# State-space scan over pairs of chunks: VectorE forms the pair inputs, GpSimd fills in the states between them

**Trace summary.** How to read it: one execution, slowest core, us unless ns; L and a number is a source line. 1 busy time by engine, 2 the same in 40 slices (tenths; PEclk the granted TensorE clock), 3 DMA queues, 4 the chain that set the end, 5 groups by cost and what they waited for, 6 DMA issues and landing times.

```text
span 1061.4 us, 18156 instructions; the slowest of 8 cores (1045.5 to 1061.4 us)
## 1 busy us (share of the span) xinstructions
PE 773.3 (73%) x5720; PEld 439.8 (41%) x5720; DVE 493.6 (46%) x769; ACT 386.7 (36%) x710; POOL 498.7 (47%) x928
## 2 busy tenths in 40 slices
PE   1257679049878677967865668903999989898995
PEld 0134346034544454544543446401564444343442
DVE  2267770971578647855773332500115434333342
ACT  2255645133346546644664422400143212112120
POOL 1744047778777777777777777774000000000000
PEclk9977989559989899888987766955579999999999
DMA  9585145451533315214409920000063022040503
GB/s 191 65 173 124 36 58 90 47 50 65 140 51 56 90 17 85 42 56 70 66 2 157 206 59 18 1 0 1 1 206 112 1 68 91 22 138 1 159 1 120
DMA packets 112174, 77.87 MB, mean 73 GB/s; under 512 B 91128, under 2 KB 100560, under 8 KB 110288
## 3 DMA queue, kind: packets, MB, share of 16 engines
q1 hardware_dynamic: 80848, 58.73, 20.6%
q0 software_dynamic: 30704, 17.83, 13.8%
q10 hardware_dynamic: 528, 0.15, 0.1%
HBM read 79.59 MB, written 29.34 MB: 103 GB/s over the span
## 4 chain that ended last, share of the span: by engine, by line
POOL 41%; PE 30%; issue 19%; DVE 3%; ACT 3%; DMA 2%; POOLq 1%; DVEq 0%; ACTq 0%; SPq 0%
PE ps L294 30%; POOL PRD L452 12%; POOL SUM L452 11%; POOL NEWR L452 9%; POOL SCG L452 4%; POOL wa_d L437 1%; POOL CAre L452 1%; POOL NCAim L452 1%; DMA out<-xres 1%; DMA WA<-w_in 1%; ACT junk L912 1%; DVE xnb L1123 1%; DVE rp L1117 1%; DVE qn L1117 0%; DVE nst L1135 0%
## 5 line engine op out<-in xcount | busy, mean ns | idle before, releaser
L294 PE MATMUL ps<-WA,xnT 128*128 128x512 bf16 (+1 forms) x1024 | 174.2, 333 | 69.4 <-DMA WA<-w_in 19.4
L294 PEld LDWEIGHTS ps<-WA,xnT 128*128 128x128 bf16 x1024 | 87.3, 109 | 144.0 <-issue 103.3
L452 POOL TENSOR_TENSOR PRD<-M,NEWR 128x128 f32<-128x128 f32 x255 | 122.5, 480 | 31.7 <-POOL NEWR L452 0.4
L452 POOL TENSOR_TENSOR SUM<-PRD,SX 128x64 f32<-128x64 f32 x256 | 111.4, 435 | 37.2 <-POOL PRD L452 0.9
L294 PE MATMUL ps<-xnT,wg 128*128 128x512 bf16 x512 | 115.7, 379 | 0.0
L452 POOL TENSOR_TENSOR NEWR<-SUM,PRD 128x64 f32<-128x64 f32 x256 | 97.3, 380 | 38.5 <-POOL SUM L452 5.9
L1060 ACT ACTIVATE PT<-ps 128x1024 bf16<-128x1024 f32 (+2 forms) x64 | 61.0, 953 | 53.3 <-PE ps L294 53.0
L294 PEld LDWEIGHTS ps<-xnT,wg 128*128 128x128 bf16 x512 | 50.1, 98 | 60.4
L1110 ACT ACTIVATE sga<-ps,bias 128x512 f32<-128x512 f32 x32 | 22.0, 687 | 141.6 <-PE ps L294 141.6
L1117 DVE TENSOR_TENSOR PT<-PT,s_band 128x1024 bf16<-128x1024 bf16 (+2 forms) x64 | 46.7, 730 | 48.3 <-ACT PT L1060 48.0
L928 ACT ACTIVATE sq<-ps 128x512 f32<-128x512 f32 x64 | 38.2, 597 | 79.6 <-PE ps L294 79.2
(11 more groups left out here) (163 smaller groups left out, 1481.8 us busy)
## 6 DMA issues: line engine op xcount, KB each, us to landing
xin<-x SPq DMA_DIRECT2D x16, 512.0 KB, 7.7
xres<-x SPq DMA_DIRECT2D x16, 512.0 KB, 4.2
out<-xres SPq DMA_DIRECT2D x16, 512.0 KB, 4.7
VA<-vtok SPq DMA_DIRECT2D x64, 64.0 KB, 2.8
wg_d<-w_in POOLq DMA_DIRECT2D x4, 1024.0 KB, 9.2
wg<-wg_d SPq DMA_DIRECT2D x4, 1024.0 KB, 10.4
wa_d<-w_in POOLq DMA_DIRECT2D x15, 256.0 KB, 5.4
WA<-wa_d SPq DMA_DIRECT2D x3, 1280.0 KB, 6.5
```

Of the source, the lines that this page charges most:

```text
L294: return T.matmul(out, lhsT, rhs, start=start, stop=stop, skip_group_check=True)
L452: return G.tensor_tensor(out=out, in0=in0, in1=in1, op=op)
```

**Starting point.**

| what | value |
|---|---|
| device time, median of 3 runs | 1066.35 us (1064.75 to 1111.94) |
| the profiled execution: device time, span of its slowest core | 1062.49 us, 1061.4 us |
| spans of the 8 cores | 1045.5 to 1061.4 us |
| busy: PE, DVE, ACT, POOL | 773.3, 493.6, 386.7, 498.7 us |
| chain that ended last, by engine | POOL 41%, PE 30%, issue 19% |
| TensorE idle before the matmuls ps<-Wt,UTr, ended by GpSimd's write-back of SX | 43.5 us |
| first scan instruction of GpSimd starts at | 248.97 us |
| GpSimd tensor_tensor on 128 x 576 float32 (SCG<-CT,pwr), mean | 1356 ns |
| VectorE tensor_tensor on 128 x 512 float32 between 185 and 193 us, and between 198 and 213 us | 0.69 us, 1.5 to 1.9 us |

**Computes.**

```python
h = rms_norm(x, norm_w)
u_a, z_a, q, k, v, z_b, g = split(h @ w_in)
# branch b: three dilated banded attentions, 8 heads of 64, 2048 tokens
y_b = (attention(q, k, v) * silu(z_b)) @ w_proj_attn
# branch a: bidirectional complex state-space recurrence, 32 groups x 64 states per direction
#   x_t = a * x_(t-1) + B u_t        (backward direction: from the last token to the first)
#   y_t = Re(C_f x_f) + Re(C_b x_b) + D u_t
y_s = gelu(bidir_s5(u_a))
y_a = ((y_s @ w_glu)[:, :512] * sigmoid((y_s @ w_glu)[:, 512:]) * silu(z_a)) @ w_proj_ssm
out = x + (sigmoid(g_a) * y_a + sigmoid(g_b) * y_b) @ w_out
```

**Modification.** A scan step now covers two chunks: s_(c+2) = A^2 s_c + (A b_(c+1) + b_(c+2)). GpSimd computes A^2 once (M16) and runs 128 steps with it. Every chunk-input unit, forward or backward, is copied by ScalarE to a float32 tile SE; ScalarE writes the first chunk of each pair to SX, and VectorE forms A times the first plus the second in four scalar_tensor_tensor instructions of 128 elements, A's parts being the per-partition factors. After every eight steps GpSimd computes the eight states between from the known ones: two multiplications and two additions on 512 elements. The late part's two waits now count two write-backs for each eight steps, 16 such rounds in all; the numbers 24 and 32 in them are unchanged. GpSimd's weight-copy issues stand at half their step numbers.

```diff
-    M.NEWR = sb("NEWR", SCAN + 1536, [128, 3, 8, 32, 2], F32)
+    M.NEWR = sb("NEWR", SCAN + 1536, [128, 8, 32, 2], F32)
+    M.PRE = sb("PRE", SCAN + 3584, [128, 2, 8, 32, 2], F32)
+    M.M16 = sb("M16", SCAN + 7680, [128, 32, 2, 2], F32)
+    M.ST = [sb("ST%d" % i, PT_ + 512 + 1024 * i, [128, 2, 128], F32) for i in range(2)]
+    M.SE = [sb("SE%d" % i, P2_ + 2048 * i, [128, 512], F32) for i in range(4)]
...
+    def pairs(t, d):
+        t = t.rearrange("p (r c) -> p r c", r=2)
+        return (t[:, :, 0:255:2], t[:, :, 1:256:2]) if d == 0 else (t[:, :, 255:0:-2], t[:, :, 254::-2])
...
+        if kind in ("sf", "sb"):
+            return S("sev"), 2 * ring[m][1] + (1 if kind == "sf" else 2)
...
+        G.wait_ge(S("m8"), 8)
+        re, im = M.M8[:, :, 0, 0:1], M.M8[:, :, 1, 0:1]
+        sq = M.SUM[0][:]
+        step(gt(sq[:, :, 0:1], re, re, ALU.mult))
+        step(gt(sq[:, :, 1:2], im, im, ALU.mult))
+        step(gt(M.M16[:, :, 1, 0:1], re, im, ALU.mult))
+        after()
+        for k in range(2):
+            gt(M.M16[:, :, k, k:k + 1], sq[:, :, 0:1], sq[:, :, 1:2], ALU.subtract).then_inc(S("m16"), 1)
+        gs(M.M16[:, :, 0, 1:2], M.M16[:, :, 1, 0:1], -2.0, ALU.mult).then_inc(S("m16"), 1)
+        G.wait_ge(S("m16"), 3)
+        gs(M.M16[:, :, 1, 0:1], M.M16[:, :, 1, 0:1], 2.0, ALU.mult).then_inc(S("m16"), 1)
...
+        G.wait_ge(S("se"), 32)
...
-        for k in range(256):
+        for k in range(128):
...
             b, i = divmod(k, 8)
-            prd, tot, new = M.PRD[k % 2], M.SUM[k % 2], M.NEWR[:, b % 3, i]
+            prd, tot, new = M.PRD[k % 2], M.SUM[k % 2], M.NEWR[:, i]
             if k:
                 G.wait_ge(S("scan_x"), k)
-            gt(prd[:], M.M8[:], prev.unsqueeze(2).broadcast_to([128, 32, 2, 2]), ALU.mult).then_inc(S("scan_p"), 1)
+            gt(prd[:], M.M16[:], prev.unsqueeze(2).broadcast_to([128, 32, 2, 2]), ALU.mult).then_inc(S("scan_p"), 1)
             G.wait_ge(S("scan_p"), k + 1)
-            gt(tot[:], prd[:, :, :, 0], M.SX[:, :, :, 2 + k], ALU.add).then_inc(S("scan_t"), 1)
+            gt(tot[:], prd[:, :, :, 0], M.SX[:, :, :, 3 + 2 * k], ALU.add).then_inc(S("scan_t"), 1)
             G.wait_ge(S("scan_t"), k + 1)
-            if i == 0 and b >= 3:
-                G.wait_ge(S("conv"), b - 2)
+            if i == 0 and b:
+                G.wait_ge(S("conv"), 2 * b)
             gt(new, tot[:], prd[:, :, :, 1], ALU.add).then_inc(S("scan_x"), 1)
             prev = new
             if i == 7:
                 G.wait_ge(S("scan_x"), k + 1)
-                G.tensor_copy(out=M.SX[:, :, :, 2 + 8 * b:10 + 8 * b],
-                              in_=M.NEWR[:, b % 3].rearrange("p s g r -> p g r s")).then_inc(S("conv"), 1)
+                n = 8 if b < 15 else 7
+                c0 = 16 * b + 4
+                for ro in range(2):
+                    gt(M.PRE[:, ro, 0:n], M.M8[:, :, ro, :].unsqueeze(1).broadcast_to([128, n, 32, 2]), M.NEWR[:, 0:n],
+                       ALU.mult).then_inc(S("even_p"), 1)
+                G.tensor_copy(out=M.SX[:, :, :, c0 - 1:c0 + 14:2],
+                              in_=M.NEWR[:].rearrange("p s g r -> p g r s")).then_inc(S("conv"), 1)
+                G.wait_ge(S("even_p"), 2 * (b + 1))
+                between = M.SX[:, :, :, c0:c0 + 2 * n - 1:2].rearrange("p g r s -> p r s g")
+                gt(M.PRE[:, :, 0:n, :, 0], M.PRE[:, :, 0:n, :, 0], between, ALU.add).then_inc(S("even_s"), 1)
+                G.wait_ge(S("even_s"), b + 1)
+                gt(between, M.PRE[:, :, 0:n, :, 0], M.PRE[:, :, 0:n, :, 1], ALU.add).then_inc(S("conv"), 1)
...
+        def s_first(k):
+            A.wait_ge(S("sev"), k + 1)
+            A.activation(out=M.SX[:, 16 * (k % 2) + k // 2, :, 2:257:2], in_=pairs(M.SE[k % 4][:], k % 2)[0],
+                         func=AF.Copy).then_inc(S("se"), 1)
...
-            elif kind == "sf":
-                A.wait_ge(S("s_mm"), 2 * n + 1)
-                if n == 0:
+            elif kind in ("sf", "sb"):
+                d = 0 if kind == "sf" else 1
+                A.wait_ge(S("s_mm"), 2 * n + d + 1)
+                if n == 0 and d == 0:
                     A.wait_ge(S("bb"), 2)
-                A.activation(out=M.SX[:, n, :, 2:258], in_=pt[:].rearrange("p (r c) -> p r c", r=2),
-                             func=AF.Copy).then_inc(S("sf"), 1)
+                    A.wait_ge(S("ba"), 8)
+                    A.wait_ge(S("bbb"), 1)
+                k = 2 * n + d
+                if k >= 4:
+                    A.wait_ge(S(kind), n - 1)
+                    A.wait_ge(S("se"), k - 3)
+                A.activation(out=M.SE[k % 4][:], in_=pt[:], func=AF.Copy).then_inc(S("sev"), 1)
+                if k:
+                    s_first(k - 1)
+                if k == 31:
+                    s_first(k)
...
-            if kind == "sb":
-                V.wait_ge(S("s_mm"), 2 * n + 2)
-                V.tensor_copy(out=M.SX[:, 16 + n, :, 257:1:-1],
-                              in_=ps[m % 8][:].rearrange("p (r c) -> p r c", r=2)).then_inc(S("sb"), 1)
+            if kind in ("sf", "sb"):
+                d = 0 if kind == "sf" else 1
+                k = 2 * n + d
+                if k == 0:
+                    V.wait_ge(S("m8"), 8)
+                if k >= 2:
+                    V.wait_ge(S("sf" if d == 0 else "sb"), n)
+                V.wait_ge(S("sev"), k + 1)
+                first, second = pairs(M.SE[k % 4][:], d)
+                st, g = M.ST[d], 16 * d + n
+                for ro in range(2):
+                    V.scalar_tensor_tensor(out=st[:, ro, :], in0=first[:, 0, :], scalar=M.M8[:, g, ro, 0:1], in1=second[:, ro, :],
+                                           op0=ALU.mult, op1=ALU.add).then_inc(S("st"), 1)
+                for ro in range(2):
+                    V.wait_ge(S("st"), 2 * k + ro + 1)
+                    ins = V.scalar_tensor_tensor(out=M.SX[:, g, ro, 3:258:2], in0=first[:, 1, :], scalar=M.M8[:, g, ro, 1:2],
+                                                 in1=st[:, ro, :], op0=ALU.mult, op1=ALU.add)
+                ins.then_inc(S(kind), 1)
```

More of the change, by code:

```diff
@@ L538, in gpsimd_program @@
         G.wait_ge(S("bb"), 2)
-        step(G.tensor_copy(out=M.BBb[:], in_=M.BB[:]))
+        G.tensor_copy(out=M.BBb[:], in_=M.BB[:]).then_inc(S("bbb"), 1)
         step(gs(M.NAI[:], M.AI[:, 0:9], -1.0, ALU.mult))
         for lo, hi, j in ((0, 16, 8), (16, 32, 0)):
[L542 to L545, removed]
+            G.tensor_copy(out=M.M8[:, lo:hi, 0, 0:1], in_=M.AR[:, j, lo:hi].unsqueeze(2)).then_inc(S("m8"), 1)
+            G.tensor_copy(out=M.M8[:, lo:hi, 1, 1:2], in_=M.AR[:, j, lo:hi].unsqueeze(2)).then_inc(S("m8"), 1)
+            gs(M.M8[:, lo:hi, 0, 1:2], M.AI[:, j, lo:hi].unsqueeze(2), -1.0, ALU.mult).then_inc(S("m8"), 1)
+            G.tensor_copy(out=M.M8[:, lo:hi, 1, 0:1], in_=M.AI[:, j, lo:hi].unsqueeze(2)).then_inc(S("m8"), 1)
         w_in_cols(M.wzb[:], 3584, 512, "d_wzb")
@@ L574, in gpsimd_program @@
         G.wait_ge(S("sb"), 16)
+        G.wait_ge(S("se"), 32)
         G.wait_ge(S("zst"), 1)
         G.wait_ge(S("gca"), 1)
+        G.wait_ge(S("m16"), 4)
         prev = M.zst[:]
-        for k in range(256):
+        for k in range(128):
+            if k == 10:
+                w_in_cols(wza_d, 512, 512, "c_wza")
             if k == 20:
-                w_in_cols(wza_d, 512, 512, "c_wza")
+                rows(wglu_d, "w_glu", "c_wglu")
+            if k == 30:
+                rows(wps_d, "w_proj_ssm", "c_wps")
             if k == 40:
[L582 to L585, removed]
                 rows(wpa_d, "w_proj_attn", "c_wpa")
-            if k in (100, 120, 140, 160):
-                i = (k - 100) // 20
+            if k in (50, 60, 70, 80):
+                i = (k - 50) // 10
                 w_in_cols(wg_d[i], (4096, 5120, 4608, 5632)[i], 512, "c_wg%d" % i)
-            if k == 180:
+            if k == 90:
                 rows(wo_d, "w_out", "c_wo")
             b, i = divmod(k, 8)
-            prd, tot, new = M.PRD[k % 2], M.SUM[k % 2], M.NEWR[:, b % 3, i]
+            prd, tot, new = M.PRD[k % 2], M.SUM[k % 2], M.NEWR[:, i]
             if k:
                 G.wait_ge(S("scan_x"), k)
-            gt(prd[:], M.M8[:], prev.unsqueeze(2).broadcast_to([128, 32, 2, 2]), ALU.mult).then_inc(S("scan_p"), 1)
+            gt(prd[:], M.M16[:], prev.unsqueeze(2).broadcast_to([128, 32, 2, 2]), ALU.mult).then_inc(S("scan_p"), 1)
             G.wait_ge(S("scan_p"), k + 1)
-            gt(tot[:], prd[:, :, :, 0], M.SX[:, :, :, 2 + k], ALU.add).then_inc(S("scan_t"), 1)
+            gt(tot[:], prd[:, :, :, 0], M.SX[:, :, :, 3 + 2 * k], ALU.add).then_inc(S("scan_t"), 1)
             G.wait_ge(S("scan_t"), k + 1)
-            if i == 0 and b >= 3:
-                G.wait_ge(S("conv"), b - 2)
+            if i == 0 and b:
+                G.wait_ge(S("conv"), 2 * b)
             gt(new, tot[:], prd[:, :, :, 1], ALU.add).then_inc(S("scan_x"), 1)
@@ L741, in tensor_program @@
         T.wait_ge(S("sb"), 16)
```

(1 more changed line is left out.)

**Forecast.** TensorE and its feeding engines were taken to bound the kernel through attention, then the wait for the last scan step. The sum was 1066 - 42 - 18 + 20 = 1026 us, stated as 1028 us, range 1010 to 1050 us.

**Effect.** Change in run time: +1.5%.

| | before | changed |
|---|---|---|
| device time, median | 1065.55 us (4 runs, 1064.19 to 1111.94) | 1083.19 us (4 runs, 1076.77 to 1160.99) |
| ratio to before | | 1.015, 95% interval 1.0089 to 1.0211 |
| profiled execution: device time, span of the slowest core | 1062.49 us, 1061.4 us | 1084.31 us, 1083.3 us |
| busy: PE, DVE, ACT, POOL | 773.3, 493.6, 386.7, 498.7 us | 797.5, 566.2, 408.4, 429.7 us |

The kernel became about 1.5% slower.

The account below looks back on a forecast made before the run.

Parts of the forecast that it names:

- GpSimd's scan falls from 478 to 325 us: GpSimd's scan: 128 steps at about 220 us plus 16 rounds at about 105 us, ending near 600 to 630 us.
- The wait is worth -42 us: Before the second output block: TensorE's idle time waiting for the last scan step goes, saving 42 us.
- A further -18 us: Behind the wait: 40 us of work at half clock was to save about 18 us.
- +20 us for the chunk inputs: Chunk-input stage: some 40 us long, but buffers let TensorE move to z_b about ten units early, adding 20 us.
- a risk for the chunk inputs: Chunk-input stage: VectorE stretched beside GpSimd, units 3.5 us, attention about 85 us later, kernel about 1090 us; slower by over 2%: 0.07.

**Why the prediction was wrong.**

The prediction was 1028 us, with a range of 1010 to 1050 us; measured were 1083.19 us. The main cause is a term that its sum did not have. The changed scan puts long GpSimd instructions beside the attention, and they hold up VectorE. After every eight steps come four instructions on 512 elements, of 1.4 to 2.5 us each. A VectorE instruction with both inputs in SBUF that meets one of them waits until it ends. In the changed kernel the first three pairs of heads took 327.2 us instead of 293.3 us (mean of the cores). With the same four instructions cut into pieces of 128 elements they took 295.9 us, and the kernel 1057.14 us instead of 1083.19 us (0.989 instead of 1.015 of the kernel before), although GpSimd then worked 36 us longer. With the four instructions left out the kernel took 1049.61 us.

The sum had -40 us, and in the means of the cores the kernel became 15.8 us slower. Of these 55.8 us 33.9 us are the attention, 15.8 us the clock behind the wait, and 9.9 us the chunk inputs; the wait gave back 4.0 us more than was foreseen.

Point by point:

- GpSimd's scan falls from 478 to 325 us and leaves the critical path: right in what it does, too short in its size. It took 361.5 us, because a round costs 8.4 us rather than the 6.6 us assumed; the write of the states between into every other bfloat16 column took 2.5 us. It ended 110 us before it was needed, so this miss cost nothing by itself.
- The wait is worth -42 us: right. The stretch from the end of the first block's GELU to the second block fell from 72.8 to 26.8 us, by 46.0 us.
- A further -18 us, because the work behind the wait would run at full clock once TensorE no longer idles: wrong. In the kernel before, the second output block runs at 1.2 GHz for all its 43.6 us. In the changed kernel TensorE was busy at full clock for all of the 20 us ahead of the block, on every core, and for the first 4 to 6 us of the block. Then the clock fell to half in the middle of unbroken matmuls, with TensorE busy for 40.16 of the next 41 us, and the block took 41.2 us. So the idle time was not what kept the clock down in this block. From its start to the end of the kernel only 2.2 us were gained.
- +20 us for the chunk inputs: the mechanism was right, the size was off. It measured +29.9 us. A quiet unit is even cheaper than the 1.3 us assumed (1.05 us). But on the slowest core the first six units fell beside the instructions of 1.2 to 1.5 us with which GpSimd makes the factors CAre and NCAim for the output blocks, and took 3 to 4 us each (on the other cores five to seven units took 2.2 to 4.2 us). With those instructions held back until the stage was over, the stage took 24.9 us instead of 39.8 us.
- The attention is not touched: never written down, and here the sum failed. The prediction named the stretching of VectorE beside GpSimd, with 0.69 us growing to 1.5 us and more at 198 to 213 us, but only as a risk for the chunk inputs. The same row applied to the 340 us in which the new rounds run beside the attention. The 1090 us that the prediction gave for this risk lie near the measured time by luck: there the stage of the chunk inputs was to take over 110 us, and TensorE left it after 39.8 us.

With only the new chunk-input stage (and the scan of 256 steps) the kernel took about 1092 us and the attention was 3 us longer than before. With only the new scan it took 1047.98 us and the attention was 35.2 us longer. So the stage costs about 32 us, the scan by itself brings about 17 us (46 us gained, 35 us given back in the attention, and some 6 us in small differences, 2.4 us of them ahead of all that was changed), and together they make the kernel slower by 16 us in the means of the cores.

Two things stay open. With the four instructions cut into pieces the first pair of heads still took 110.1 us instead of 105.8 us. With them left out it took 116.0 us; 3.3 us of that are a wait of TensorE behind a weight copy that this edit moved onto two other transfers, and the rest no run separates. What keeps the clock at 1.2 GHz in the output blocks was not tried either.

**What to carry to other kernels.**

When work moves to GpSimd in longer instructions, its price is not in GpSimd's column: count the VectorE instructions with two SBUF inputs that run beside it, and let each one that meets a long instruction wait until that ends. Where such work must run beside VectorE, cut it short; here four times as many instructions took 36 us more of GpSimd and gave back 31 us of attention. And before a low clock is booked as the price of a wait, look whether it rises while the work behind the wait runs: in the kernel before it stood at 0.50 for all 43.6 busy us of the second output block, so an end of the wait promised little.

**What the runs showed of the hardware.**

- VectorE is held up by the single GpSimd instruction more than by GpSimd's load. The same work on 512 elements for each instruction gave a mask multiplication of 857 ns, and on 128 elements, with 36 us more of GpSimd time, 762 ns (730 ns with the scan's short steps and a cast alone).
- A VectorE multiplication with one input in PSUM took 675 to 696 ns each of the 512 times, in each of the seven kernels, whatever GpSimd did beside it.
- TensorE ran in its output blocks at 1.2 GHz while its records show it busy for 43.88 of 45 us (before) and 40.16 of 41 us (changed). In the changed kernel the clock fell from 1.00 to 0.50 about 5 us into the second block, with TensorE busy all the time before and after.
- GpSimd needs 2.5 us to write 512 bfloat16 results to every other column from a float32 tile, also with VectorE idle (2.45 us at 294.93 us of the changed kernel), against 1.4 us for a multiplication with 512 float32 results to a plain tile.
